# Attention probabilities transposed by DMA instead of TensorE and ScalarE, in a transformer block on eight cores

### What does this kernel compute?

```python
    h = rms_norm(x, attn_norm_w[l])
    q, k, v, gate_b, gate_c, u = jnp.split(h @ w_in[l], split_idx, axis=-1)
    attn = banded_attention(q, k, v, sink_logits[l])      # below
    conv = gate_b * dwconv3(gate_c * u, mix_conv_w[l], mix_conv_b[l])
    mixed = jnp.concatenate([rms_norm(attn, ...), rms_norm(conv, ...)], axis=-1)
    x = x + mixed @ w_out[l]
    h = rms_norm(x, ffn_norm_w[l])
    g = dwconv3(h @ w_gate[l], ffn_conv_w[l], ffn_conv_b[l])
    x = x + (jax.nn.silu(g) * (h @ w_up[l])) @ w_down[l]
    return rms_norm(x, final_norm_w)

def banded_attention(q, k, v, sinks):       # 128-query blocks, 3 key blocks each
    scores = jnp.einsum('bnqhgd,bnkhd->bnhgqk', qb, kb) * scale
    scores = jnp.where(valid, scores + bias, NEG_INF)
    probs = jax.nn.softmax(jnp.concatenate([scores, sink], axis=-1), axis=-1)[..., :-1]
    return jnp.einsum('bnhgqk,bnkhd->bnqhgd', probs.astype(v.dtype), vb)
```

### What was edited?

ScalarE issues one DMA transpose for each step, from `pn` straight to `pt` in SBUF, in place of three TensorE transposes into PSUM and a ScalarE copy. The 2-query steps move 16 rows, of which 2 are used. The value product comes five steps behind the scores rather than four; the transpose is issued three steps behind them, after the output copies of the step five behind. `pt` is aligned to 32 bytes and the arena grows by 32 bytes.

```diff
--- before.py
+++ after.py
@@ -30,7 +30,7 @@
 H2T = XRES + 65664
 MIXT = H2T + 32832
 REST = MIXT + 32832
-ARENA = REST + 78184
+ARENA = REST + 78216
 H1T = A0
 QT = H1T + 41024
 KT = QT + 16416
@@ -54,7 +54,7 @@
 JUNK = R2 + 16452
 PBUF = JUNK + 772
 PN = PBUF + 3080
-PT = PN + 2304
+PT = (PN + 2304 + 31) // 32 * 32
 BIAST = PT + 1536
 KMASK = BIAST + 6144
 SQC = KMASK + 2816
@@ -277,8 +277,7 @@
         self.s_exp = s("s_exp")
         self.rcp = s("rcp")
         self.pn = s("pn")
-        self.t_mm = s("t_mm")
-        self.ptc = s("ptc")
+        self.d_pt = [s("d_pt0"), s("d_pt1")]
         self.pv_mm = s("pv_mm")
         self.ave = s("ave")
         self.st_mm = s("st_mm")
@@ -408,7 +407,7 @@
         hq, i, nq = att(n)
         e.wait_ge(s.rcp, n + 1)
         if n >= 3:
-            e.wait_ge(s.t_mm, n - 2)
+            e.wait_ge(s.d_pt[(n - 3) % 2], 16 * ((n - 3) // 2 + 1))
         e.tensor_scalar_mul(out=m.pn[n % 3][0:nq, :], in0=m.pf[n % 2][0:nq, 0:384],
                             scalar1=m.st[0:nq, ST_RCP + n % 3:ST_RCP + n % 3 + 1]).then_inc(s.pn, 1)
 
@@ -540,22 +539,12 @@
                            start=False, stop=True)
         ins.then_inc(s.s_mm, 1)
 
-    def turn(n):
-        hq, i, nq = att(n)
-        e.wait_ge(s.pn, n + 1)
-        if n >= 1:
-            e.wait_ge(s.ptc, n)
-        for kb in range(3):
-            ins = e.transpose(out=m.psb(6)[:, kb, 0:nq], in_=m.pn[n % 3][0:nq, 128 * kb:128 * kb + 128],
-                              identity=m.ident[0:nq, 0:nq])
-        ins.then_inc(s.t_mm, 1)
-
     def mix_values(n):
         hq, i, nq = att(n)
         g = hq // 4
         if n == 0:
             e.wait_ge(s.vn, 1)
-        e.wait_ge(s.ptc, n + 1)
+        e.wait_ge(s.d_pt[n % 2], 16 * (n // 2 + 1))
         if n >= 1:
             e.wait_ge(s.ave, 2 * n)
         for kb in range(3):
@@ -584,10 +573,8 @@
     for x in range(NSEG):
         if 0 <= x - AO < NATT:
             scores(x - AO)
-        if 0 <= x - AO - 3 < NATT:
-            turn(x - AO - 3)
-        if 0 <= x - AO - 4 < NATT:
-            mix_values(x - AO - 4)
+        if 0 <= x - AO - 5 < NATT:
+            mix_values(x - AO - 5)
         if x == NATT + AO + 5:
             e.wait_ge(s.ave, 2 * NATT)
             for k in range(3):
@@ -782,12 +769,13 @@
                      bias=st[0:nq, ST_MIN + n % 3:ST_MIN + n % 3 + 1],
                      accum_out=st[0:nq, ST_DEN + n % 3:ST_DEN + n % 3 + 1]).then_inc(s.s_exp, 1)
 
-    def turned_out(n):
+    def turn(n):
         hq, i, nq = att(n)
-        e.wait_ge(s.t_mm, n + 1)
+        rows = 128 if i < 9 else 16
+        e.wait_ge(s.pn, n + 1)
         if n >= 2:
             e.wait_ge(s.pv_mm, n - 1)
-        e.activation(out=m.pt[n % 2][:, :, 0:nq], in_=m.psb(6)[:, 0:3, 0:nq], func=AF.Copy).then_inc(s.ptc, 1)
+        e.dma_start_transpose(out=m.pt[n % 2][:, :, 0:rows], in_=m.pn[n % 3][0:rows, :]).then_inc(s.d_pt[n % 2], 16)
 
     def values_out(n):
         hq, i, nq = att(n)
@@ -824,10 +812,10 @@
     for x in range(NSEG + 1):
         if x == AO - 2:
             v_scaled()
+        if 0 <= x - AO - 5 < NATT:
+            values_out(x - AO - 5)
         if 0 <= x - AO - 3 < NATT:
-            turned_out(x - AO - 3)
-        if 0 <= x - AO - 4 < NATT:
-            values_out(x - AO - 4)
+            turn(x - AO - 3)
         if 0 <= x - AO < NATT:
             exp_scores(x - AO)
         if x == NATT + AO + 6:
```

### What did one profiled run look like?

How to read it: one execution, slowest core, us unless ns; L and a number is a source line. 1 busy time by engine, 2 the same in 40 slices (tenths; PEclk the granted TensorE clock), 3 DMA queues, 4 the chain that set the end, 5 groups by cost and what they waited for, 6 DMA issues and landing times.

```text
span 1411.4 us, 22046 instructions; the slowest of 8 cores (1408.7 to 1411.4 us)
## 1 busy us (share of the span) xinstructions
PE 1370.8 (97%) x8508; PEld 798.5 (57%) x8508; DVE 650.5 (46%) x946; ACT 351.9 (25%) x656; POOL 218.8 (16%) x267
## 2 busy tenths in 40 slices
PE   5999999999999999999999999999999999999995
PEld 3666666666666555554455554445555445555475
DVE  4665666655533444443234444234444323444366
ACT  4645566643222311110011110001111001111231
POOL 1134555530010000000000000000000000100332
PEclk9999999999999999999999999999999999999997
DMA  9993333345972844453555443537544354951023
GB/s 214 205 155 57 59 61 61 61 60 94 255 119 44 127 75 75 75 75 56 83 82 85 76 74 54 82 55 117 75 75 75 56 83 73 164 80 16 1 88 153
DMA packets 34502, 126.15 MB, mean 89 GB/s; under 512 B 3936, under 2 KB 4064, under 8 KB 32352
## 3 DMA queue, kind: packets, MB, share of 16 engines
q0 software_dynamic: 23360, 97.30, 45.0%
q1 hardware_dynamic: 11040, 27.44, 5.9%
HBM read 213.63 MB, written 8.39 MB: 157 GB/s over the span
## 4 chain that ended last, share of the span: by engine, by line
PE 91%; DVE 3%; DMA 2%; issue 2%; ACT 2%; POOL 0%; SPq 0%; ACTq 0%; DVEq 0%; POOLq 0%
PE ps L640 22%; PE ps L660 21%; PE ps L680 16%; PE ps L517 14%; PE ps L576 8%; PE ps L715 3%; DMA arena<-xA 2%; DVE arena L1107 1%; PE ps L549 1%; PE ps L564 1%; PE ps L535 1%; PE ps L493 1%; PE ps L482 1%; PE ps L570 0%; DVE arena L1120 0%
## 5 line engine op out<-in xcount | busy, mean ns | idle before, releaser
L640 PE MATMUL ps<-arena 128*128 128x342 bf16 x2112 | 317.3, 308 | 0.0
L660 PE MATMUL ps<-arena 128*128 128x512 bf16 x1408 | 315.5, 380 | 0.0
L640 PEld LDWEIGHTS ps<-arena 128*128 128x128 bf16 x2112 | 205.9, 98 | 110.4
L517 PE MATMUL ps<-arena 128*128 128x342 bf16 (+1 forms) x1536 | 236.9, 309 | 0.1
L660 PEld LDWEIGHTS ps<-arena 128*128 128x128 bf16 x1408 | 137.9, 98 | 164.4 <-issue 0.2
L680 PE MATMUL ps<-arena 128*128 128x512 bf16 x1056 | 228.4, 379 | 0.0
L875 ACT ACTIVATE arena<-arena 128x1024 f32<-128x1024 f32 x44 | 54.6, 1241 | 607.1 <-DVE arena L1079 607.1
L517 PEld LDWEIGHTS ps<-arena 128*128 128x128 bf16 x1536 | 145.5, 97 | 68.4 <-issue 0.4
L680 PEld LDWEIGHTS ps<-arena 128*128 128x128 bf16 x1056 | 103.4, 98 | 124.6
L1079 DVE TENSOR_TENSOR arena<-ps,arena 128x1026 f32<-128x1026 f32 x44 | 54.0, 1227 | 207.9 <-PE ps L640 207.8
L1102 DVE TENSOR_TENSOR arena<-ps,arena 128x512 f32<-128x512 f32 x96 | 66.5, 692 | 156.5 <-PE ps L680 156.4
(11 more groups left out here) (96 smaller groups left out, 972.3 us busy)
## 6 DMA issues: line engine op xcount, KB each, us to landing
arena<-w_gate POOLq DMA_DIRECT2D x44, 512.0 KB, 5.9
arena<-w_up POOLq DMA_DIRECT2D x44, 512.0 KB, 6.0
arena<-w_down POOLq DMA_DIRECT2D x16, 1408.0 KB, 11.8
arena<-w_in POOLq DMA_DIRECT2D x32, 512.0 KB, 6.2
arena<-xT SPq DMA_DIRECT2D x16, 513.0 KB, 17.5
arena<-w_out POOLq DMA_DIRECT2D x16, 512.0 KB, 6.2
arena<-xB SPq DMA_DIRECT2D x16, 321.0 KB, 16.2
arena<-xA SPq DMA_DIRECT2D x16, 320.0 KB, 15.6
```

What stands on the lines that cost most here:

```text
L517: ins = e.matmul(ps[:, bk * 512:bk * 512 + n], lhsT=m.wob[:, (b + 4) % 8, kc, :], rhs=m.h1T[:, kc, c0:c0 + n], start=(kc == 0), stop=(kc = ...
L640: ins = e.matmul(ps[:, (GATE_BANK + k) * 512:(GATE_BANK + k) * 512 + SEG], lhsT=m.gub[:, sl, kc, :], rhs=m.h2T[:, kc, SEG * k:SEG * (k + 1 ...
L660: ins = e.matmul(ps[:, off:off + w], lhsT=m.gub[:, sl, kc, :], rhs=m.h2T[:, kc, cc:cc + w], start=(kc == 0), stop=(kc == 15))
```

### How fast was the old version?

| | before |
|---|---|
| time, median of 3 runs | 1414.26 us (1411.98 to 1414.66) |
| profiled execution, its own time | 1412.47 us |
| profiled execution, span of the slowest core | 1411.4 us |
| span of the fastest core | 1408.7 us |
| TensorE busy | 1370.8 us (97%) |
| VectorE, ScalarE, GpSimd busy | 650.5, 351.9, 218.8 us |
| TensorE's share of the chain that ended last | 91% |

### What was expected?

TensorE sets the pace at 3.09 us a step; transposes landing late beside weight loads stretch it to 3.4 us, 0.3 us more, 22 us over 72 steps, giving 1436 us, in 1389 to 1540.

### Did it help?

The edit cost 2.3% of the run time.

The changed kernel takes 1446.12 us (median of four runs, 1443.52 to 1450.25) against 1414.26 us before (median of three, 1411.98 to 1414.66): the ratio is 1.0231, with a 95% interval of 1.0216 to 1.0247.

A forecast was written before the change was run, and what follows sets the result against it.

The forecast's parts named there:

- the two outcomes, 1391 and 1436 us: Whole kernel: 1391 us if issue and landing both fit, 1436 us if transposes land late; the slower held a little likelier.
- A gain of at most 24 us, to 1390 us: TensorE, attention steps: three transposes a step removed, 0.11 us busy each, 0.33 us a step, 24 us over 72 steps.
- ScalarE's issue, put at 1.1 us: ScalarE, each step: about 1.9 us of work kept, 0.85 us free; a 1.1 us issue makes 3.0 us, gain nearly gone.
- Two buffers give about 4.2 us to land: Issue to use: two steps (5.5 us) less about 1.3 us; landing in 5 to 7 us makes a step 3.4 us.

### Why was the prediction right?

The prediction said slower, 1436 us, for a loss on landing times; it came out slower at 1446 us. It held the two outcomes, 1391 and 1436 us, nearly equal, and its range of 1389 to 1540 us took in both: the mechanism is right, the choice was close to even. Main cause: the DMA transposes share the DMA engines with the weight loads. Alone a transpose of 128 x 384 lands 2.3 us after its issue; issued within some half a microsecond of a 512 KB weight load it lands after 5.5 to 8.6 us, and with two buffers TensorE waits for it, 42.5 us more in all than before. With the weight loads of that stage cut to an eighth (the kernel leaves out the other weights) and all else as changed, transposes landed in 2.4 us (median) and the kernel took 1406 us.

Point by point:

- *A gain of at most 24 us, to 1390 us.* This step failed in size. It took the busy time of the transposes for their place in TensorE's list, but matmuls overlap. In the timeline of before, TensorE's, the starts tell it:

```profile
202.56 0.33 PE L535 MATMUL ps<-arena 128*128 128x384 bf16 x1
202.72 0.33 PE L549 MATMUL ps<-arena 128*128 128x128 bf16 x3
202.89 0.33 PE L564 MATMUL ps<-arena 128*128 128x128 bf16 x3
203.06 0.60 PE L517 MATMUL ps<-arena 128*128 128x342 bf16 x3
```

  Three transposes are shown as 0.33 us busy, but the value products (L564) start 0.17 us after them. Over 72 steps that is 14.1 us by the sum of starts, some 2 us of waits included. With the transposition left out altogether the kernel took 1403.5 us, a gain of 11 us. The Trainium skill, in "VectorE: DVE Perf Modes", section "The three transpose paths", gives 390 ns for a 128 x 128 transpose on TensorE and 1309 ns by DMA. As a place in a list of matmuls this case shows far less than the former, 0.17/3 = 0.06 us; of the latter it shows three blocks in one DMA, 2.3 us from issue to landing.
- *ScalarE's issue, put at 1.1 us, would bring ScalarE to 3.0 us a step and eat the gain.* The size was right (1.20 us), though its source was weak: 1.1 us was the mean over 16 issues that took from 0.33 to 4.59 us in the trace of before. The effect was wrong: issued from the idle SyncE instead, the kernel took 1446.41 us, no less than the changed kernel (the median core was 5 us shorter); with small weight loads and all issues left on ScalarE, 1406 us. The prediction added the issue to ScalarE's work, but in part they ran at once: a copy of 0.27 us that started at 178.98 us lies inside the issue from 178.86 to 180.06 us.
- *Two buffers give about 4.2 us to land; beside a weight load it takes 5 to 7, so a step takes 3.4 us.* Right, and the step that decided. A landing less the wait that it caused, 8.6 - 3.9, gives some 4.7 us, landing beside a load ran to 8.6 us, and the mean step came to 3.49 us. That it came so near is in part luck: the forecast spread the late landing over all steps, while the median landing was 4.0 us and 25 of the 72 steps waited, for 0.3 to 6.5 us each. The limit is the time that two steps and the buffers allow: with six transposed buffers, five of `pn` and three steps between issue and use, all changed at once, all waits for transposes but the first were gone, and a step took 2.96 us, less than the 3.09 us before.
- *Not foreseen: the start and the clock.* The first transposes meet the loads that start the loop and land after 12.0 and 13.7 us. And the waits cost more than themselves: around four of them the granted clock fell to its lower level for some microseconds, and the projection products there took 6.8 us more. The step of 3.49 instead of 3.4 us is 6 us over 72 steps, and the first wait alone is 6.5 us; by this estimate the two account for the 10 us above the forecast, and a little more.

The sum by the two traces, on one core, is -14.1 for the transposes, +42.5 for the waits, +6.8 at the lower clock and -0.1 for the value products: 35.1 us, as much as the loop is longer. That weight load and transpose meet is shown by the runs. The transpose hardly gets a share beside the load but comes behind it: in 19 of 21 transposes issued within half a microsecond of a load, half of the packets started only after nine tenths of the load's had ended. Whether another order of the queues would change that was not tried.

### What carries over to other kernels?

Before work moves from TensorE to a DMA, count what it takes in TensorE's list from start to start of the matmuls, not by busy time: here 14.1 us and not 24. Then look at what else the DMA engines do in that stage: the landing time that counts is the one beside the largest load, here 8.6 us and not 2.3, and it needs as many buffers and steps as cover it, at the start of the loop too. With enough of both the steps were faster than before, 2.96 us against 3.09, but the gain to be had, 11 us, is soon lost: one wait at the start took 10.0 us.

### What did the runs show of the hardware?

- A DMA transpose of 128 x 384 in bf16 from SBUF to SBUF held the issuing queue 1.20 us on ScalarE and 1.17 us on SyncE, and landed 2.3 us after the start of its issue when alone.
- An issue of 1.2 us a step on ScalarE cost little: the kernel took 1446.1 us with it and 1446.4 us with the issues on SyncE, and the median core 1440.3 and 1435.5 us.
- A 96 KB transpose issued within some half a microsecond of a 512 KB weight load from another queue landed after 5.5 to 8.6 us instead of 2.3. In one read packet by packet, none of its packets had started 5.4 us after its issue, and the load took 97.5% of the 16 DMA engines' time in the last 3.0 us of these.
- After a wait of 3.9 us TensorE's granted clock read 0.57 from 191 to 195 us and then 1.00, so a wait can cost some of the work behind it as well: 6.8 us in all in this loop.
